# Retention with q, k, v and masked scores as fp16 halves, three products each, and gate tiles between the heads

**Profile.** One profiled execution on the slowest core, in us unless ns is written; L12 is line 12 of the kernel. 1 busy time (PEld: TensorE's weight loads), 2 busy tenths in 40 slices (PEclk: granted clock), 3 DMA queues, 4 the chain that ended last, 5 costly groups with the idle time before them and its releaser, 6 DMA issues.

```text
span 1755.0 us, 44889 instructions
## 1 busy us (share of the span) xinstructions
PE 1533.4 (87%) x20486; PEld 1194.0 (68%) x20486; DVE 1307.8 (75%) x790; ACT 1019.0 (58%) x650; POOL 285.4 (16%) x140
## 2 busy tenths in 40 slices
PE   6799999999999999967988988797789879877985
PEld 5556756887688887757776767576657666676652
DVE  6756766833443244378999999999999999999994
ACT  5333433331233222357888778777887878777773
POOL 2144144200000100332034401101110111011101
PEclk9899999999999999978999989899899989989997
DMA  9300502230019241258999999999999999999994
GB/s 317 125 1 1 174 25 72 72 97 25 1 61 347 94 147 52 97 207 343 392 420 429 423 422 423 423 429 423 422 422 430 423 423 427 424 423 423 428 421 157
DMA packets 81429, 476.69 MB, mean 272 GB/s; under 512 B 5223, under 2 KB 50793, under 8 KB 56010
## 3 DMA queue, kind: packets, MB, share of 16 engines
q1 hardware_dynamic: 78829, 470.31, 65.9%
q0 software_dynamic: 1968, 4.92, 1.4%
q10 hardware_dynamic: 556, 0.32, 0.1%
HBM read 464.78 MB, written 10.75 MB: 271 GB/s over the span
## 4 chain that ended last, share of the span: by engine, by line
PE 37%; DMA 34%; DVE 15%; ACT 9%; issue 4%; POOL 1%; SPq 0%; ACTq 0%; DVEq 0%; POOLq 0%
PE ps_all L1364 25%; DMA slot<-in_w_exp_down 18%; DMA slot<-in_w_exp_gate 14%; DVE wl L1294 9%; ACT wh L841 5%; PE ps_all L1387 3%; PE ps_all L1498 2%; PE ps_all L1445 1%; DMA h_rows<-ye,tok 1%; ACT wh L778 1%; DVE wsp L924 1%; PE ps_all L1719 1%; PE ps_all L1721 1%; PE ps_all L1720 1%; DVE tmz L1065 1%
## 5 line engine op out<-in xcount | busy, mean ns | idle before, releaser
L1294 DVE SCALAR_TENSOR_TENSOR wl<-slot,wh 128x4096 f16<-128x4096 f32 x184 | 815.1, 4458 | 50.2 <-ACT wh L841 50.0
L841 ACT ACTIVATE wh<-slot 128x4096 f16<-128x4096 f32 x184 | 664.2, 3616 | 184.7 <-DMA slot<-in_w_exp_down 73.2
L1719 PE MATMUL ps_all<-xcur,wl 128*128 128x66 f16 x4096 | 412.8, 197 | 130.9 <-ACT hid L849 104.0
L1719 PEld LDWEIGHTS ps_all<-xcur,wl 128*128 128x128 f16 x4096 | 394.0, 102 | 134.2 <-ACT hid L849 102.9
L1720 PE MATMUL ps_all<-xcur,wh 128*128 128x66 f16 x4096 | 412.5, 197 | 2.4 <-issue 2.4
L1721 PE MATMUL ps_all<-xcur,wh 128*128 128x66 f16 x4096 | 412.1, 200 | 2.3 <-issue 2.3
L1720 PEld LDWEIGHTS ps_all<-xcur,wh 128*128 128x128 f16 x4096 | 394.2, 100 | 3.6 <-issue 3.3
L1721 PEld LDWEIGHTS ps_all<-xcur,wh 128*128 128x128 f16 x4096 | 394.2, 100 | 3.2 <-issue 3.2
L1364 PE MATMUL ps_all<-xnt,wsp 128*128 128x272 f16 (+1 forms) x2688 | 312.5, 279 | 4.4 <-DVE zt_c L1083 3.5
L1364 PEld LDWEIGHTS ps_all<-xnt,wsp 128*128 128x128 f16 x2688 | 264.6, 99 | 52.7 <-issue 8.8
L557 POOL DMA_INDIRECT h_rows<-ye,tok x16 | 94.4, 5900 | 782.6 <-ACT ye L858 782.6
(11 more groups left out here) (268 smaller groups left out, 1648.7 us busy)
## 6 DMA issues: line engine op xcount, KB each, us to landing
slot<-in_w_exp_gate SPq DMA_DIRECT2D x64, 2048.0 KB, 21.0
slot<-in_w_exp_up SPq DMA_DIRECT2D x64, 2048.0 KB, 21.2
slot<-in_w_exp_down SPq DMA_DIRECT2D x64, 2048.0 KB, 21.5
raw<-in_w_in SPq DMA_DIRECT2D x32, 1024.0 KB, 6.2
raw<-in_w_ret_out SPq DMA_DIRECT2D x4, 1024.0 KB, 12.5
raw<-in_w_hy_out SPq DMA_DIRECT2D x4, 1024.0 KB, 8.4
raw<-in_w_o SPq DMA_DIRECT2D x4, 1024.0 KB, 5.0
win_t<-in_c_win SPq DMA_DIRECT2D x2, 1280.0 KB, 7.1
```

The source lines that it names most:

```text
L841: nc.scalar.activation(wh[c % RING][:, :], slot[(c + 2) % SLOTS][:, :], ACT.Copy, scale=W_S).then_inc(S["w_hi"], 1)
L1294: nc.vector.scalar_tensor_tensor(wl[c % RING][:, :], slot[(c + 2) % SLOTS][:, :], W_S, wh[c % RING][:, :], ALU.mult, ALU.subtract).then_in ...
L1719: nc.tensor.matmul(dst, lo, xcur[:, k, 0, :], start=k == 0 and t % TIL == 0, stop=False, skip_group_check=True)
```

**Old kernel.**

| | us |
|---|---|
| time, median of 3 runs (1754.78 to 1756.63) | 1756.08 |
| profiled execution, its own time | 1756.79 |
| its span in the trace | 1755.0 |
| TensorE busy in the span | 1533.4 |
| VectorE busy | 1307.8 |
| ScalarE busy | 1019.0 |
| GpSimd busy | 285.4 |

**Computes.**

```python
q = rotary(q, pos); k = rotary(k, pos) * 128 ** -0.5      # per head, T x 128
mask[i, j] = exp(lf * (i - j)) if i >= j else exp(lb * (j - i))
o = ((q @ k.T) * mask) @ v                                # per head, T x 256
o = head_rms_norm(o, g)
y_a = (silu(g_ret) * o) @ w_ret_out
...
h = h + (sigmoid(gate_a) * y_a + sigmoid(gate_b) * y_b) @ w_o
h = h + expert_choice_moe(rms_norm(h, norm2_g), ...)      # 16 experts
```

**Change tried.** After the rotation, ScalarE casts each q and k tile to fp16 and GpSimd subtracts to get the low half (before, GpSimd only added the two rotation terms). Values are cast by ScalarE from PSUM, and VectorE writes the low half. A masked score goes from VectorE into one of three fp32 buffers; ScalarE casts it, and GpSimd (VectorE for the 16-row block) writes the low half. The 16-row block stacks its three products in one matmul of 80 rows. Scores and outputs are then three fp16 products each; N stays in fp32. The order on TensorE is the list `RETENTION`, with GR 0 and 1 among the first heads, GR 2 after the last outputs.

```diff
+RETENTION = (("S", 0), ("S", 1), ("GR", 0), ("O", 0), ("S", 2), ("GR", 1), ("O", 1), ("N", 0), ("S", 3), ("O", 2), ("N", 1),
+             ("O", 3), ("N", 2), ("GR", 2), ("N", 3), ("GR", 3), ("GR", 4), ("GR", 5), ("GR", 6), ("GR", 7))
...
-            add(("V", c, k), "v_evac", c * NT + k + 1)
+            add(("V", c, k), "v_split", c * NT + k + 1)
...
+        qs = [sb(f"qs{i}", [128, T], F32, TOP + 16960 + 2112 * i) for i in range(2)]
+        s32 = [sb(f"s32_{i}", [128, T], F32, at) for i, at in enumerate((TOP + 8512, TOP + 10624, TOP + 21184))]
+        tbr = [sb(f"tbr{i}", [128, T], F32, TOP + 16960 + 2112 * i) for i in range(2)]
+        sgr = [sb(f"sgr{i}", [128, T], F32, YA + 16896 + 2112 * i) for i in range(2)]
         qk = sb("qk", [128, 8, T], F32, TOP + 39744)
-        v = sb("v", [128, NT, D], F32, TOP + 56640)
-        sc = [sb(f"sc{i}", [128, NT, T], F32, TOP + 77120 + 10560 * i) for i in range(2)]
+        qkp = sb("qkp", [128, 8, 2, T], F16, TOP + 39744)
+        vp = sb("vp", [128, NT - 1, 2, D], F16, TOP + 56640)
+        vx = sb("vx", [128, D], F16, TOP + 73024)
+        scp = [sb(f"scp{i}", [128, NT - 1, 2, T], F16, TOP + 77120 + 9504 * i) for i in range(2)]
+        scx = [sb(f"scx{i}", [128, T], F16, TOP + 85568 + 9504 * i) for i in range(2)]
...
+            pool.wait_ge(S["y_done"], 8)
+            for t in scx:
+                nc.gpsimd.memset(t[:, :], 0.0).then_inc(S["pads_two"], 1)
+
+            def qk_low(i):
+                pool.wait_ge(S["qk_hi"], i + 1)
+                nc.gpsimd.tensor_tensor(qkp[:, i, 1, :], qs[i % 2][:, :], qkp[:, i, 0, :], ALU.subtract).then_inc(S["qk_lo"], 1)
+
             for i in range(8):
                 pool.wait_ge(S["rot_mul"], i + 1)
-                nc.gpsimd.tensor_tensor(qk[:, i, :], rot[0][:, :], rot[1][:, :], ALU.add).then_inc(S["rot_ready"], 1)
+                if i >= 2:
+                    pool.wait_ge(S["qk_lo"], i - 1)
+                nc.gpsimd.tensor_tensor(qs[i % 2][:, :], rot[0][:, :], rot[1][:, :], ALU.add).then_inc(S["rot_sum"], 1)
+                if i:
+                    qk_low(i - 1)
+            pool.wait_ge(S["mask_arg"], HEADS)
+            nc.gpsimd.memset(vx[:, :], 0.0).then_inc(S["pads_two"], 1)
+            qk_low(7)
+            for hh in range(HEADS):
+                for k in range(1, NT):
+                    n = hh * NT + k
+                    pool.wait_ge(S["sc_hi"], n + 1)
+                    nc.gpsimd.tensor_tensor(scp[hh % 2][:, k - 1, 1, :], s32[n % 3][:, :], scp[hh % 2][:, k - 1, 0, :], ALU.subtract).then_inc(S["sc_lo"], 1)
...
             for hh in range(HEADS):
                 act.wait_ge(S["mask_arg"], hh + 1)
                 nc.scalar.activation(mask[:, hh, :], marg[0][:, :], ACT.Exp).then_inc(S["mask_ready"], 1)
-                if hh < 3:
-                    raw_hi(C_Q + 3 + hh)
+                for i in (2 * hh, 2 * hh + 1):
+                    act.wait_ge(S["rot_sum"], i + 1)
+                    nc.scalar.activation(qkp[:, i, 0, :], qs[i % 2][:, :], ACT.Copy).then_inc(S["qk_hi"], 1)
+                    if hh < 3 and i % 2 == 0:
+                        raw_hi(C_Q + 3 + hh)
             for c in range(4):
                 raw_hi(C_V + 2 + c)
                 for k in range(NT):
                     p, j = TS[k][1], AT[("V", c, k)]
                     act.wait_ge(S["tile_done"], j + 1)
                     if c == 0 and k == 0:
-                        act.wait_ge(S["rot_mul"], 8)
-                        act.wait_ge(S["mask_arg"], HEADS)
-                    nc.scalar.activation(v[0:p, k, CW * c:CW * c + CW], pair(j, 0, CW, p), ACT.Copy, scale=1.0 / W_S).then_inc(S["v_evac"], 1)
-            for hh in range(HEADS):
+                        act.wait_ge(S["pads_two"], 3)
+                    cols = slice(CW * c, CW * c + CW)
+                    to = vp[:, k - 1, 0, cols] if k else vx[0:p, cols]
+                    nc.scalar.activation(to, pair(j, 0, CW, p), ACT.Copy, scale=1.0 / W_S).then_inc(S["v_hi"], 1)
+                    if k == 0:
+                        nc.scalar.activation(vx[64:64 + p, cols], pair(j, 0, CW, p), ACT.Copy, scale=1.0 / W_S).then_inc(S["v_dup"], 1)
+
+            def score_high(hh):
+                if hh >= 2:
+                    act.wait_ge(S["tile_done"], AT[("O", hh - 2, 1)] + 1)
+                for k, (_, p) in enumerate(TS):
+                    n = hh * NT + k
+                    act.wait_ge(S["sc_ready"], n + 1)
+                    to = scp[hh % 2][:, k - 1, 0, :] if k else scx[hh % 2][0:p, :]
+                    nc.scalar.activation(to, s32[n % 3][0:p, :], ACT.Copy).then_inc(S["sc_hi"], 1)
+                    if k == 0:
+                        nc.scalar.activation(scx[hh % 2][32:32 + p, :], s32[n % 3][0:p, :], ACT.Copy).then_inc(S["sc_dup"], 1)
+
+            def out_rows(hh):
                 for j2 in range(2):
                     j = AT[("O", hh, j2)]
                     act.wait_ge(S["tile_done"], j + 1)
+                    nc.scalar.activation(qk[:, hh + 4 * j2, :], full(j), ACT.Copy).then_inc(S["sq_ready"], 1)
                     if hh:
                         act.wait_ge(S["tile_done"], AT[("N", hh - 1)] + 1)
-                    nc.scalar.activation(qk[:, hh + 4 * j2, :], full(j), ACT.Copy).then_inc(S["sq_ready"], 1)
                     nc.scalar.activation(sqb[:, j2, :], full(j), ACT.Square).then_inc(S["sq_ready"], 1)
+
+            def norm_root(hh):
                 j = AT[("N", hh)]
                 act.wait_ge(S["tile_done"], j + 1)
                 nc.scalar.activation(rs[:, hh, :], full(j), ACT.Sqrt, scale=1.0 / DV, bias=eps).then_inc(S["rms_root"], 1)
-            for c in range(4):
-                raw_hi(C_GR + 2 + c)
-                for j in (2 * c, 2 * c + 1):
-                    act.wait_ge(S["tile_done"], AT[("GR", j)] + 1)
-                    if j >= 2:
-                        act.wait_ge(S["yain_prod"], j - 1)
-                    nc.scalar.activation(sgt[j % 2][:, :], full(AT[("GR", j)]), ACT.Silu, scale=1.0 / W_S).then_inc(S["silu_ready"], 1)
-                    act.wait_ge(S["yain_prod"], j + 1)
-                    nc.scalar.activation(yain[:, j, 0, :], tb[j % 2][:, :], ACT.Copy).then_inc(S["yain_hi"], 1)
+
+            def gate_silu(j):
+                act.wait_ge(S["tile_done"], AT[("GR", j)] + 1)
+                if j >= 2:
+                    act.wait_ge(S["yain_prod"], j - 1)
+                nc.scalar.activation(sgr[j % 2][:, :], full(AT[("GR", j)]), ACT.Silu, scale=1.0 / W_S).then_inc(S["silu_ready"], 1)
+
+            def yain_high(j):
+                act.wait_ge(S["yain_prod"], j + 1)
+                nc.scalar.activation(yain[:, j, 0, :], tbr[j % 2][:, :], ACT.Copy).then_inc(S["yain_hi"], 1)
+
+            score_high(0)
+            score_high(1)
+            gate_silu(0)
+            out_rows(0)
+            score_high(2)
+            gate_silu(1)
+            out_rows(1)
+            norm_root(0)
+            score_high(3)
+            raw_hi(C_GR + 2)
+            out_rows(2)
+            norm_root(1)
+            raw_hi(C_GR + 3)
+            out_rows(3)
+            norm_root(2)
+            yain_high(0)
+            gate_silu(2)
+            norm_root(3)
+            yain_high(1)
+            gate_silu(3)
+            raw_hi(C_GR + 4)
+            for j in range(4, KD):
+                yain_high(j - 2)
+                gate_silu(j)
+                if j == 5:
+                    raw_hi(C_GR + 5)
+            yain_high(KD - 2)
+            yain_high(KD - 1)
...
-                    dve.wait_ge(S["rot_ready"], i)
+                    dve.wait_ge(S["rot_sum"], i)
...
-            raw_lo(C_V + 2)
-            raw_lo(C_V + 3)
-            raw_lo(C_V + 4)
-            raw_lo(C_V + 5)
+            for c in range(4):
+                raw_lo(C_V + 2 + c)
+                for k, (_, p) in enumerate(TS):
+                    j = AT[("V", c, k)]
+                    cols = slice(CW * c, CW * c + CW)
+                    dve.wait_ge(S["v_hi"], c * NT + k + 1)
+                    if k == 0:
+                        dve.wait_ge(S["v_dup"], c + 1)
+                    hi, lo = (vp[:, k - 1, 0, cols], vp[:, k - 1, 1, cols]) if k else (vx[0:p, cols], vx[32:32 + p, cols])
+                    nc.vector.scalar_tensor_tensor(lo, pair(j, 0, CW, p), 1.0 / W_S, hi, ALU.mult, ALU.subtract).then_inc(S["v_split"], 1)
...
+            def scores(hh):
+                for k, (s0, p) in enumerate(TS):
+                    n, j = hh * NT + k, AT[("S", hh, k)]
+                    dve.wait_ge(S["tile_done"], j + 1)
+                    if n >= 3:
+                        h3, k3 = divmod(n - 3, NT)
+                        dve.wait_ge(S["sc_hi"], n - 2)
+                        if k3:
+                            dve.wait_ge(S["sc_lo"], (NT - 1) * h3 + k3)
+                        else:
+                            dve.wait_ge(S["sc_dup"], h3 + 1)
+                            dve.wait_ge(S["sc_lox"], h3 + 1)
```

(153 more changed lines are left out.)

**Forecast.** The prediction took TensorE to bound the changed stages: 23 us saved at best in heads and gate tiles, less 4 us of waits and 1.5 us in q, k, v, net 17.5 us, giving 1738.5 us, range 1733 to 1747.

**Effect.** New time over old: 0.9912, so faster.

The kernel takes 1741.62 us (median of 5 runs, 1736.92 to 1745.22) against 1756.08 us (1754.78 to 1758.04) before: ratio 0.9912, interval 0.9900 to 0.9924, so 14.5 us less. The forecast was 1738.5 us, between 1733 and 1747. The profiled execution took 1742.83 us itself, with a span of 1741.0 us.

The account below looks back on a forecast made before the run.

Parts of the forecast that it names:

- TensorE bounds this part, and what it saves reaches the end: Heads, gate tiles and the work behind: TensorE busy 63.8 of 68.8, all of 44.2 and all of 173.8 us; savings reach the end.
- Price of the products: Scores and outputs: 0.115 us per fp16 matmul; scores go from 19.2 to 13.8 us, outputs from 39.0 to 23.9.
- 4 us of waits in the heads: Heads: GpSimd's score splits back up in the first two, the last head's scores await a PSUM slot; 4 us lost.
- 1.5 us given back in the q, k, v stage: q, k, v stage: ScalarE's new casts stand ahead of weight splits that VectorE waits for; about 1.5 us lost.
- The slower alternative: Heads: handovers not covered by gate tiles, 5.9 us exposed per head, 24 us, time about 1760 us; chance of slower 0.06.

**Why the prediction was right in size, and where its terms were off.**

**The cause.** The kernel is 14.5 us faster because TensorE's work in the retention shrank: each fp32 matmul of the scores and outputs became three fp16 ones, which together take less time. Heads and gate tiles together went from 114.0 to 90.9 us. With the fp16 products alone, all gate tiles behind the heads, the stage took 93.3 us and the kernel 1743.23 us (before, in the same session, 1757.30); with the order alone, gate tiles between the heads and products in fp32, 109.1 us and 1751.16 us.

| heads and gate tiles, us | gate tiles behind the heads | gate tiles between them |
|---|---|---|
| fp32 products | 114.0 | 109.1 |
| three fp16 products | 93.3 | 90.9 |

The products are worth 20.7 us alone, the order 4.9 alone and 2.4 on top of them.

**TensorE bounds this part, and what it saves reaches the end: held.** TensorE was busy 109.0 of 114.0 us before and 88.9 of 90.9 after, and the 172.8 us up to `w_o` stayed 172.9.

**Price of the products: held.** The forecast took 0.48 us for an fp32 and 0.115 us for an fp16 matmul from the trace before and got 20.5 us saved (5.4 in the scores, 15.1 in the outputs). In the run with the products alone TensorE's busy time in the stage fell by 19.8 us, and the stage, with its idle time, by 20.7. The Trainium skill, "FP8 and Floating Point Precision", section "TensorE Precision Notes", says that a true fp32 product takes four passes through the array; the trace agrees, at 0.48 / 0.115 = 4.2.

**4 us of waits in the heads: too high.** They were 2.1 us. Both causes that the forecast named were there: 1.2 us for the square root that frees a PSUM slot, and 0.7 us for mask products that VectorE holds back until GpSimd has split an earlier score tile. But GpSimd splits a score tile in 1.19 us, not the 1.48 us that the forecast took over from its additions, so a head needs 4.75 us of it instead of 5.9. The whole stage saved 23.1 us, where the forecast had 19 net of waits: 1.9 us are the smaller waits, the rest lies in the stage before (114.0 us, not 113) and in TensorE's work (88.9 us, not 90).

**1.5 us given back in the q, k, v stage: the step that failed, as its path was followed only half way.** The stage grew by 7.0 us in the profiled executions (93.2 to 100.2), and by 6.0 in the run with the products alone. The forecast looked at ScalarE's casts ahead of the weight splits. They do delay them: the high half of the weight chunk that stands ahead of the first value tiles ended 0.7 us after VectorE's last rotation product before, and 3.9 us after it in the change. What the forecast left out is the handover behind: a value tile's PSUM slot is now released by VectorE's low half, not by ScalarE's copy as before, and VectorE had that weight chunk to split first, for 2.8 us. The eight q and k tiles took TensorE 37.9 us as before; the loss is all from the first value tile on, 62.3 us instead of 55.3. (The 36.2 of 40 us that the forecast read for VectorE are from a stretch that holds 10.8 us of value tiles; in the 37.9 us of q and k tiles it was busy 30.8.) TensorE waited 2.6 us for the last rotations (1.9 before) and 2.7 us for the first low half (no wait before). Its granted clock fell to 0.61 and 0.57 in the 4.4 and 4.0 us behind these waits, and its busy time grew by 3.6 us; with the 3.4 us of added waits (5.3 against 1.9) that is the 7.0. With the first five value tiles split ahead of that chunk, the stage took 95.2 us and the kernel 1737.32 us: 5.0 us less than in the change, and 4.0 less than with the products alone, whose program is the change's up to there.

**The slower alternative did not occur.** It wanted 5.9 us of casts and low halves exposed per head. With every gate tile moved behind the heads the waits in them were about 4 us in all: the scores of the next head and the outputs of the last one cover the handovers nearly as well as a gate tile, with 2.4 us more in the stage.

**The sum.** The two misses lean opposite ways: 4 us more saved in the heads, 5.5 us more lost ahead of them, 16.1 us net in the two stages where 17.5 were forecast. That the time came within 3.1 us of the forecast is in part luck. The two stages give 16.1 us, the profiled executions differ by 14.0; the rest lies in stretches that the change leaves alone:

| us | before | change | products alone | order alone | change, values first |
|---|---|---|---|---|---|
| to the first q tile | 311.3 | 308.5 | 313.4 | 312.9 | 312.6 |
| q, k, v | 93.2 | 100.2 | 99.2 | 93.1 | 95.2 |
| heads and gate tiles | 114.0 | 90.9 | 93.3 | 109.1 | 90.8 |
| to the first expert's input | 266.2 | 266.0 | 264.5 | 264.5 | 266.3 |
| first expert | 103.2 | 107.9 | 103.2 | 103.4 | 102.8 |
| to the end | 867.1 | 867.5 | 868.8 | 867.2 | 869.1 |

The change's execution was 2.8 us earlier than the one before it at the first q tile and took 4.7 us longer in the first expert. The program is the same there in all five but for two short clears on GpSimd, and three of the four kernels with a new middle part show neither. What set those two stretches in that one execution stays open; the stages' sums, not the single span, carry the argument.

**What to carry to other kernels.**

Where TensorE bounds a stage in fp32, three fp16 products save what their prices say, here about 0.48 against 3 x 0.115 us: the sum from the trace before gave 20.5 us, and TensorE's busy time fell by 19.8. In this kernel the casts and splits that make the halves cost most where they changed who releases a PSUM slot: look at what the releasing engine has in its queue ahead of that tile, and put the release first. A wait of TensorE of a few us may cost more behind it, in clock: here up to 3.4 us of busy time behind waits of 2.2 and 2.7 us.

**What the runs showed of the hardware.**

**The granted clock after waits.** In the change TensorE waited 0.43, 2.17 and 2.69 us at the start of the value tiles, and the stretches of 4.4 and 4.0 us after the last two show 0.61 and 0.57 in mean, so mostly the lower level, 1.2 GHz, ahead of 1.00 again. With the products alone a wait of 4.36 us was followed by 4 us at 0.60. With the first value tiles split ahead of the weight chunk, waits of 1.75 and 2.00 us, with 2.8 us of matmuls between them, left it at 1.00, as did 1.88 us in the kernel before. The Trainium skill, "TensorE: Matmul & The Clock Gate", section "What's actually happening", describes two clock levels, chosen by how busy the engine has lately been; the trace agrees, with these means between the levels. Against the kernel with the early split, TensorE's busy time in the stage was 3.4 us longer in the change and 1.6 us longer with the products alone.

**GpSimd beside VectorE.** The same kind of subtraction on GpSimd takes 1.19 us when VectorE is idle or works from PSUM, and up to 3.28 us beside it. GpSimd in the change (start us, us):

```profile
347.95 3.28 POOL L534 TENSOR_TENSOR qkp<-qs,qkp 128x528 f16<-128x528 f32 x1
352.35 1.81 POOL L540 TENSOR_TENSOR qs<-rot,rot 128x528 f32<-128x528 f32 x1 [1.13 <-DVE rot L1239]
354.13 2.07 POOL L534 TENSOR_TENSOR qkp<-qs,qkp 128x528 f16<-128x528 f32 x1
...
360.61 1.19 POOL L534 TENSOR_TENSOR qkp<-qs,qkp 128x528 f16<-128x528 f32 x1
```

VectorE's 2.29 us split of a weight chunk from 347.89 us runs beside the 3.28 us one, and its mask product takes 2.10 us from 353.04 us, beside GpSimd operations of 1.81 and 2.07 us. The Trainium skill, "SBUF — State Buffer", section "SBUF: two separate sides", says that the two engines share one pair of ports, and that one blocks the other for a whole instruction when VectorE reads two inputs from SBUF; the trace agrees, as both of these read two, and the 3.28 us are near the 2.2 us until VectorE's split ends plus 1.19.
